# A part of the modulation moved from the first down projection to the V tiles of the first retention pair

**Trace summary.** One profiled execution on the slowest core, in us unless ns is written; L12 is line 12 of the kernel. 1 busy time (PEld: TensorE's weight loads), 2 busy tenths in 40 slices (PEclk: granted clock), 3 DMA queues, 4 the chain that ended last, 5 costly groups with the idle time before them and its releaser, 6 DMA issues.

```text
span 1894.6 us, 27239 instructions
## 1 busy us (share of the span) xinstructions
PE 1860.0 (98%) x11143; PEld 1670.9 (88%) x11143; DVE 904.8 (48%) x1682; ACT 623.4 (33%) x884; POOL 122.3 (6%) x145
## 2 busy tenths in 40 slices
PE   6999999999999999999999999999999999999998
PEld 5778987699978999888999999997788998899987
DVE  5416455665633565345442343436246563365633
ACT  4333233553311333244322222233235332233312
POOL 4101110010000000021000000000000000000002
PEclk8999999999999999999999999999999999999999
DMA  9934632723353222223222321326621322332221
GB/s 275 343 136 82 75 117 78 265 80 89 111 199 90 67 66 89 67 85 119 82 78 73 106 66 48 116 92 228 199 62 45 89 66 70 86 82 73 66 89 56
DMA packets 191971, 204.09 MB, mean 108 GB/s; under 512 B 8155, under 2 KB 157395, under 8 KB 188307
## 3 DMA queue, kind: packets, MB, share of 16 engines
q1 hardware_dynamic: 179075, 179.55, 31.4%
q0 software_dynamic: 4736, 12.66, 2.7%
q10 hardware_dynamic: 8080, 10.74, 1.7%
HBM read 190.28 MB, written 8.45 MB: 105 GB/s over the span
## 4 chain that ended last, share of the span: by engine, by line
PE 90%; DVE 5%; issue 2%; ACT 2%; DMA 1%; POOL 1%; SPq 0%; DVEq 0%; POOLq 0%
PE PJ L1963 42%; PE AT L1973 12%; PE PJ L1973 9%; PE PJ L2142 9%; PE PJ L2113 3%; PE AT L2017 2%; PE AT L1942 1%; PE AT L2337 1%; PE AT L2353 1%; PE PJ L2017 1%; DVE h_both L1351 1%; DVE uT L1334 1%; PE AT L2350 1%; PE AT L2292 1%; PE AT L2178 1%
## 5 line engine op out<-in xcount | busy, mean ns | idle before, releaser
L1963 PE MATMUL PJ<-h_both,w_high 128*128 128x320 f32 x3584 | 674.6, 310 | 0.0
L1963 PEld LDWEIGHTS PJ<-h_both,w_high 128*128 128x128 f32 x3584 | 562.4, 188 | 3.0 <-issue 1.7
L1779 DVE SCALAR_TENSOR_TENSOR sq<-PJ,cols,sq 128x127 f32<-128x127 f32 (+4 forms) x504 | 188.9, 431 | 237.4 <-ACT sq L1181 216.2
L1963 PE MATMUL PJ<-h_both,w_low 128*128 128x320 f32 x1280 | 291.8, 309 | 0.0
L1367 DVE TENSOR_TENSOR w_low<-ring,w_high 128x2048 fp32r<-128x2048 f32 (+1 forms) x64 | 142.1, 2221 | 167.4 <-ACT w_high L836 167.4
L1963 PEld LDWEIGHTS PJ<-h_both,w_low 128*128 128x128 f32 x1280 | 213.7, 188 | 0.0
L836 ACT ACTIVATE w_high<-ring 128x2048 fp32r<-128x2048 f32 (+1 forms) x64 | 118.7, 1855 | 204.9 <-PE PJ L1973 140.0
L2142 PE MATMUL PJ<-w_high,h_both 128*128 128x256 f32 (+1 forms) x672 | 160.2, 329 | 0.0
L1381 DVE TENSOR_TENSOR ring_low<-ring,w_high 128x2048 fp32r<-128x2048 f32 x37 | 84.6, 2287 | 130.6 <-ACT w_high L854 129.6
L1181 ACT ACTIVATE sq<-PJ,cols 128x640 f32<-128x640 f32 x80 | 70.9, 886 | 183.9 <-PE PJ L1963 183.9
L2142 PEld LDWEIGHTS PJ<-w_high,h_both 128*128 128x128 f32 x672 | 114.4, 190 | 15.6 <-issue 4.3
(11 more groups left out here) (331 smaller groups left out, 2654.1 us busy)
## 6 DMA issues: line engine op xcount, KB each, us to landing
ring<-in_ffn_w_up SPq DMA_DIRECT2D x88, 512.0 KB, 5.0
ring<-in_ret_w_in SPq DMA_DIRECT2D x24, 1024.0 KB, 7.7
ring<-in_ffn_w_down SPq DMA_DIRECT2D x40, 512.0 KB, 4.7
hT<-in_ada_w SPq DMA_DIRECT2D x14, 1024.0 KB, 7.2
ring<-in_ml_w_in SPq DMA_DIRECT2D x12, 1024.0 KB, 13.6
xT<-in_ada_w SPq DMA_DIRECT2D x11, 1024.0 KB, 7.0
turn<-in_ada_w SPq DMA_DIRECT2D x8, 1024.0 KB, 6.7
ring<-in_ret_w_out SPq DMA_DIRECT2D x6, 1024.0 KB, 5.0
```

What stands on the lines that cost most here:

```text
L1779: ins = v.scalar_tensor_tensor(o, z, scalar, o, ALU.mult, ALU.add)
L1963: ins = pe.matmul(PJ[:, s, b, 0:HALF], w[:, at + k * step:at + k * step + P], x[:, k, b * HALF:(b + 1) * HALF], start=(k == 0 and n == 0), ...
```

**Old kernel.**

- median of three runs: 1896.88 us
- span of the profiled execution: 1894.6 us
- TensorE matmul busy: 1860.0 us, 98%
- VectorE busy: 904.8 us, 48%
- ScalarE busy: 623.4 us, 33%
- DMA, mean: 108 GB/s
- share of TensorE in the chain that ended last: 90%

**Computes.**

```python
for i in range(DEPTH):
    sh1, sc1, g1, sh2, sc2, g2 = modulation(cond, ada_w[i], ada_b[i])
    u = rmsnorm(x, norm_gain[i, 0]) * (1 + sc1) + sh1
    y = mlstm_mixer(u, ...) if i % 2 == 0 else retention_mixer(u, ...)
    x = x + g1 * rmsnorm(y, norm_gain[i, 1])
    u = rmsnorm(x, norm_gain[i, 2]) * (1 + sc2) + sh2
    x = x + g2 * rmsnorm(conv_ffn(u, ...), norm_gain[i, 3])
```

**Modification.** The eight steps of the fifth part leave the runs of layer 0's first down projection. They now stand, two at a time, behind V tiles 1 to 4 of layer 1's first pair of heads. Their weights come into three places in `hT`, memory that the heads fill later, instead of two places in `y_tok`; the row copy goes to `sq` instead of `ada_rows`, and the product and its transpose to banks 1 and 0 of `AT` instead of one bank of `PJ`. The transposes stand between the two last V tiles. VectorE's modulation and factor come after the rotary embedding and before the low part of the first gate unit. GpSimd writes the factor out after the heads' loop. The loads are issued by the same queue as the weights of the pair.

```diff
-        gap_places = (y_tok[:, 0:4, WIDE:2 * WIDE], y_tok[:, 0:4, 0:WIDE])
+        gap_units = hT[:, 4:14, :].rearrange("p a t -> p (a t)")[:, 0:3 * UNIT].rearrange("p (n m) -> p n m", m=UNIT)
+        gap_rows = sq[:, 0, 0:512]
...
-        GAP_AT = {0: (0, 1), 3: (2, 3), 6: (4, 5), 9: (6, 7)}
+        GAP_STEPS = {1: (0, 1), 2: (2, 3), 3: (4, 5), 4: (6, 7)}
...
             def load_gap(k):
...
+                if k >= 3:
+                    sp.wait_ge(gap_made, k - 2)
+                sp.dma_start(gap_units[:, (k + 1) % 3, :], ada_unit(P_GAP, k)).then_inc(gap_full[k % 3], 16)
...
                     load_v(0)
+                    load_gap(0)
+                    load_gap(1)
                     sp.wait_ge(led_out, 2)
+                    load_gap(2)
                     swap()
+                    load_gap(3)
+                    load_gap(4)
                     load_gates(0)
+                    for k in range(5, KT):
+                        load_gap(k)
                     load_qk(1)
...
# ScalarE, V tiles of the pair
                         if first and c == 2:
                             ada_row_out(P_EARLY[0])
+                        if led and c == CH - 1:
+                            ada_row_out(P_GAP)
                     high_unit(0, 2)
...
# VectorE
                         v.tensor_tensor(qk[:, :, PROMPT:TOK], qk[:, :, PROMPT:TOK], swapped[:, :, :],
                                         ALU.add).then_inc(rope_ready, 1)
+                        if first:
+                            modulate(P_GAP)
+                            v.wait_ge(row_out, 64)
+                            post_factor(1, 0)
+                            v.tensor_copy(wait_here[:, :], eps[:, :]).then_inc(factor_ready, 1)
                         low_unit(0)
...
# TensorE
+            def gap_step(k):
+
+                if k == 0:
+                    pe.wait_ge(ada_row, P_GAP)
+                    pe.wait_ge(led_out, 2)
+                pe.wait_ge(gap_full[k % 3], 16 * (k // 3 + 1))
+                for j in range(4):
+                    ins = pe.matmul(ada_out(P_GAP, j, k), silu(k), gap_units[:, (k + 1) % 3, j * 512:(j + 1) * 512],
+                                    start=(k == 0), stop=(k == KT - 1))
+                ins.then_inc(gap_made, 1)
...
                         value_tile(PJ[:, s, 0, :], c, w_high_both, low_both).then_inc(made[2], 1)
...
+                        for k in GAP_STEPS.get(c, ()) if led else ():
+                            gap_step(k)
...
                         ins = value_tile(PJ[:, s, c, 0:DV], c, w_high[1], ring_low[3])
+                        if led and c == 0:
+                            ada_turn(P_GAP)
...
                         pe.wait_ge(rope_ready, ron.add())
+                        if led:
+                            pe.wait_ge(mod_ready, P_GAP + 1)
...
                             down_run(part, n, c).then_inc(run_done, 1)
-                            if part == 0 and layer == 0:
-                                for k in GAP_AT.get(CH * n + c, ()):
-                                    if k == 0:
-                                        pe.wait_ge(pj_free[0], free[0].now())
-                                    early_step(GAP_N + k, P_GAP, k)
-                                if n == 3 and c == 0:
-                                    ada_turn(P_GAP)
```

More of the change, by code:

```diff
@@ L259, in hybrid_step @@
         TURN_BANKS = (AT[:, 1, :], AT[:, 3, :])
-        ADA_BANKS = ((AT[:, 1, :], AT[:, 0, :]),) * 3 + ((AT[:, 0, :],) * 2, (PJ[:, 0, 1, :],) * 2, (AT[:, 1, :], AT[:, 0, :]))
+        ADA_BANKS = ((AT[:, 1, :], AT[:, 0, :]),) * 3 + ((AT[:, 0, :],) * 2, (AT[:, 1, :], AT[:, 0, :]), (AT[:, 1, :], AT[:, 0, :]))
         ring_full = [sem(f"ring_full{s}") for s in range(SLOTS)]
@@ L272, in hybrid_step @@
         early_full, early_made = [sem("early_full0"), sem("early_full1")], [sem("early_made0"), sem("early_made1")]
+        gap_full, gap_made = [sem("gap_full0"), sem("gap_full1"), sem("gap_full2")], sem("gap_made")
         early_more = [sem("early_more0"), sem("early_more1"), sem("early_more2"), sem("early_more3")]
@@ L319, in hybrid_step @@
         P_START, P_EARLY, P_OUT, P_GAP, P_TURN = 0, (1, 2), 3, 4, 5
-        GAP_N = 2 * KT + KT
-        GAP_AT = {0: (0, 1), 3: (2, 3), 6: (4, 5), 9: (6, 7)}
+        GAP_STEPS = {1: (0, 1), 2: (2, 3), 3: (4, 5), 4: (6, 7)}
         OUT_STEPS = {0: 1, 2: 2, 3: 3, 5: 4, 6: 5, 8: 6, 9: 7}
@@ L324, in hybrid_step @@
         OUT1_UNITS = 8
-        TURN_N = GAP_N + KT
+        TURN_N = 2 * KT + KT
         OUT1_N = TURN_N + KT - len(OUT1_SLOT)
@@ L564, in _ @@
                     if kind == "down":
[L565 to L568, removed]
                         for n, (nh, k0, nk) in enumerate(LAST_UNITS[int(first > 0)]):
-                            if ahead and n >= 3:
-                                load_gap(2 * n - 4)
-                                load_gap(2 * n - 3)
                             sp.wait_ge(l_split[n % 2], splits[n % 2].add())
@@ L740, in _ @@
                     read_pre(1)
-                    pool.wait_ge(factor_ready, 5)
-                    write_rows(2, 0, post_a[:, 0, :, :])
                     pool.wait_ge(row_in, ROWS_IN[1])
@@ L751, in _ @@
                 else:
+                    pool.wait_ge(factor_ready, 5)
+                    write_rows(2, 0, post_a[:, 0, :, :])
                     pool.wait_ge(state_out, 64 * A_HEADS + 32 * B_HEADS)
@@ L867, in ada_row_out @@
                 elif part == P_GAP:
-                    a.wait_ge(early_made[1], (GAP_N + KT) // 2)
+                    a.wait_ge(gap_made, KT)
                 elif part == P_TURN:
@@ L871, in ada_row_out @@
                 a.wait_ge(ada_done, part)
-                a.activation(ada_rows, ADA_BANKS[part][0], ACT.Copy).then_inc(ada_row, 1)
+                a.activation(gap_rows if part == P_GAP else ada_rows, ADA_BANKS[part][0], ACT.Copy).then_inc(ada_row, 1)
             def start_row_out(c):
@@ L1229, in last_down @@
                     for n in range(len(units)):
-                        if part == 0 and layer == 0 and n == 2:
-                            ada_row_out(P_GAP)
                         if part == 0 or n + 2 < len(units):
@@ L1809, in last_down @@
                                 v.tensor_copy(y_tok[:, c, nh * WIDE:(nh + 1) * WIDE], PART_BANKS[0][nh][c]).then_inc(bank_read, 1)
[L1810 to L1814, removed]
                         if part == 1 and n == 2:
@@ L1934, in early_step @@
                 else:
-                    places = ((h_units[:, n % 2, :],) if n < GAP_N else
-                              [gap_places[n % 2][:, j, :] for j in range(4)] if n < TURN_N else (turn[n % 2],))
+                    places = ((h_units[:, n % 2, :],) if n < TURN_N else (turn[n % 2],))
                     pe.wait_ge(early_full[n % 2], 16 * late_full(n))
@@ L1950, in ada_turn @@
                 for t in range(4):
-                    ins = pe.transpose(ADA_BANKS[part][1][:, t * P:(t + 1) * P], ada_rows[:, t * P:(t + 1) * P], ident)
+                    ins = pe.transpose(ADA_BANKS[part][1][:, t * P:(t + 1) * P],
+                                       (gap_rows if part == P_GAP else ada_rows)[:, t * P:(t + 1) * P], ident)
                 ins.then_inc(ada_done, 1)
@@ L2451, in last_down @@
                             down_run(part, n, c).then_inc(run_done, 1)
-                            if part == 0 and layer == 0:
-                                for k in GAP_AT.get(CH * n + c, ()):
-                                    if k == 0:
-                                        pe.wait_ge(pj_free[0], free[0].now())
-                                    early_step(GAP_N + k, P_GAP, k)
-                                if n == 3 and c == 0:
-                                    ada_turn(P_GAP)
                     if part == 0:
                         pe.wait_ge(bank_read, READ_AT[2 * layer + 1] + 7)
-                        if layer == 0:
-                            pe.wait_ge(mod_ready, P_GAP + 1)
                         return
```

**Predicted.** TensorE was taken to bound the kernel at both ends: -8.1 us removed and +8.1 us added sum to 0, plus 0.7 us for load waiting. Forecast: no measurable change, 1897.6 us, likely between 1893.5 and 1902.5.

**Effect.** The edit cost 0.67% of the run time.

The changed kernel takes 1910.45 us (median of six runs, 1907.6 to 1911.14) against 1897.24 us before: a ratio of 1.0067 with a 95% interval of 1.0056 to 1.0077. It is slower by 0.7%, some 13 us, and lies above the predicted range. One of the six executions of the kernel before took 2829.84 us; the ratio leaves it out.

What follows compares the result with a forecast made beforehand.

Steps and rivals of the forecast that it cites:

- TensorE is full at both ends and the sum of removed and added steps is zero: First down projection and first pair's V tiles: no idle time in either; steps and transposes cost -8.1 + 8.1 = 0 us.
- the loads are barely in time, for 0.7 us: V tiles: a 1 MB load lands in 7.2 us, needed after 7.5; 0.7 us added for gate weights queued among them.
- the strongest way to a slower kernel: V tiles: loads 3, 5 and 7 each land 3 us late behind gate weights, TensorE waits, about 1906 us; slower by over 2%: 0.01.
- nothing else of the change reaches the end: Behind the last V tiles: two more microseconds hidden by those tiles and the scores; the factor write got no term.

**Why the prediction was wrong.**

It said no measurable change, 1897.6 us with a range up to 1902.5. The kernel became 0.7% slower, 1910.45 against 1897.24 us (ratio 1.0067, interval 1.0056 to 1.0077). The cause is two waits of TensorE with a fall of its clock behind each. The first, 4.1 us, is for a modulation load queued behind gate weights. The second, 3.9 us, is in the last head, where GpSimd's writes of the modulation factor now stand ahead of the load of the head's start state. With both taken away, by issuing the modulation loads ahead of the gate weights and the writes behind the last state load, the moved steps cost nothing that can be measured: 1897.86 us, ratio 0.9998 (0.9988 to 1.0007).

**That TensorE is full at both ends and the sum of removed and added steps is zero: right.** The estimate was 8.1 us out and 8.1 us in. With both waits away the traces have 8.76 out and 8.94 in. Each is 0.7 to 0.8 us more than estimated, and their difference, 0.2 us, is as good as the zero forecast.

**That the loads are barely in time, for 0.7 us: the first step that failed, a mis-sized term.** The modulation weights come in eight loads, 0 to 7, into three places, so from load 3 on each waits for a step to free its place. The prediction took 7.2 us for a load, the median of the loads before, against 7.5 us until it is needed, and 0.7 us for the gate weights in the same queue. For load 3 that held: it landed after 7.3 us, in time. For load 5, the first behind the gate weights, the term of 0.7 us came out as 4.1 us of waiting and 2.2 us of lower clock. But the DMA share of 0.39 was that of the kernel before. Five modulation loads of 1 MB, two of gate weights and the swapped q and k pass between 886 and 912 us in the new one, and there the DMA engines are full (share 1.02 to 1.06, 370 to 422 GB/s). Load 5 is issued at 899.99 us, when the two gate loads (2 MB) and loads 3 and 4 have been issued within the 7.5 us before it, and lands after 11.6 us. So TensorE waits. Issuing the modulation loads ahead of the gate weights, with load 5 issued at the same time and landing after 5.6 us, cut that wait to 0.4 us and brought the kernel from 1910.45 to 1905.13 us. A fourth place in memory did not help: with the factor writes put behind the state load in both, it took 1905.1 us with four places and 1904.66 with three, and the load was issued hardly sooner (899.79 us against 900.35), since issuing the gate weights held the queue until then. The prediction's own sentence on the strongest way to a slower kernel named this queue and these loads, with three waits of 3 us and 1906 us in all. One long wait came instead of three.

**That nothing else of the change reaches the end: the second step that failed, by being left out.** The change moved a small write of GpSimd too: the factor, 2 x 1024 single values, went from layer 0 to behind the heads' loop. The prediction put it at nothing without a word. There it starts at 1287.10 us, and the load of the last head's start state (the state load) at 1289.64. That load takes 9.7 us instead of 2.1; VectorE needs it 7 us after its issue, so TensorE waits 3.9 us. The kernel before with only this write moved took 1904.6 us (ratio 1.0039, interval 1.0026 to 1.0052) and has the same wait. The changed kernel with only this write put behind the state load took 1904.66 us. So each of the two causes is worth 5 to 7 us, and together they make the whole within what these runs resolve.

**What a wait costs beyond itself.** The prediction's sum had no such term. Behind the 4.1 us wait the granted clock is 0.50; the step that follows takes 1.89 us instead of 1.04, and the V tile after it 7.05 us where the same tile takes 5.67 without the wait. That is 2.2 us on top of 4.1. In the last head the output matmuls take 7.94 us (1304.02 to 1311.96) instead of 5.53, 2.4 us on top of 3.9. The two together are 12.6 of the 13.9 us by which the span grew. The rest is small: 0.6 us had been lost ahead of the down projection, 0.5 us went behind the last head, and 0.2 us is the new place. With the steps placed one tile later, the waits for them were 1.4 us in all, the longest 1.2, the granted clock stayed at 1.00 there, and the kernel took 1899.98 us. The Trainium skill, "TensorE: Matmul & The Clock Gate", Part 1, says that the array runs at 1.2 GHz after idling and returns to 2.4 GHz once busy again. The traces agree, 0.50 granted behind both long waits and 1.00 soon after.

**Why so small a write costs so much.** Shown is that it is the written pieces under way ahead of the load, and not who issues them or where GpSimd stands. Issued by ScalarE ahead of the state load, in the same queue, they stretched it to 10.7 us. With two more such writes, of which one was issued ahead of the load, it took 19.4 us, and the kernel 1912.75 us. Issued in the first pair, 0.5 us behind the state load there, they cost nothing: that load landed in 2.1 us, and the kernel took 1898.01 us. Packed in 128 runs of 32 bytes instead of 1024 single values they still stretched it to 7.3 us, which the 7 us of slack nearly hid (1899.63 us, TensorE waiting 1.1 us). So the cost is not proportional to the number of pieces. In the five traces that have both landings, the second state load lands 0.6 to 3.0 us behind the last write issued ahead of it: in the changed kernel at 1300.53 us, the write at 1297.58. In the run with ScalarE's writes the DMA engines were busy for 0.75 of the 10 us behind the load's issue and moved only 24 GB/s, with 1922 packets under 512 bytes: so the pieces took the engines' time. For GpSimd's own writes the trace doesn't show this, as it has only 32 packets of their queue in the 9.9 us behind the load's issue. Why packing them helped so little stays open. The Trainium skill, "DMA: Bandwidth & Descriptors", Rules for kernel authors, says that a non-contiguous last dimension becomes one descriptor per element, and that DMAs of all issuing engines share the same 16 DMA engines. The ScalarE run agrees with both: its trace has 2130 packets under 512 bytes between 1280 and 1300 us, for 2048 values, against 47 in the kernel before between 1279 and 1292, and the writes' own queue made no difference (10.7 us against 10.3).

**What to carry to other kernels.**

When work moves into a full stretch, add up the DMA bytes of that stretch anew and follow the one queue in order: a load's time to landing in a calmer place is no bound, and changing the order of the issues helped where one more buffer did not. Follow every line of a diff to its new place in time, tiny scattered writes above all, and ask which small transfer with little slack comes right behind them. A wait of 4 us on the engine that sets the end cost here half as much again in clock, while waits of 1.1 and 1.2 us left the granted clock at 1.00. No version tried beat the kernel before, as one expects where both places are full.

**What was not expected of the hardware.**

- Two writes of 4 KB, in single 4-byte values, take 9.4 us to land, and a load of 2 x 128 KB issued behind them takes 9.7 to 10.7 us instead of 2.1, with 25 GB/s moved on the DMA engines meanwhile. With a third such write ahead of it and a fourth 9 us behind, it took 19.4 us. The same bytes in runs of 32 bytes still make it 7.3 us. Issued 0.5 us ahead of the writes, such a load took 2.1 us.
- With the writes issued by ScalarE, the DMA engines were busy for 0.75 of the time at only 24 GB/s.
- Issuing can itself take long when many loads are under way: the two gate loads took the issuing queue 5.45 us in the changed kernel, right behind two modulation loads and the swapped q and k, and 1.06 us when issued last, from 908.48 us on in the kernel with the modulation loads first. That the queue was full is inferred; the traces show only how long the issue took.
